# Router operations over both token tiles at once, overflow table beside the gather, first expert round peeled

### What does this kernel compute?

```python
def moe_swiglu(h, w_router, w1, w3, w2):
    logits = jnp.einsum('bnd,de->bne', h, w_router, preferred_element_type=jnp.float32)
    top_val, top_idx = lax.top_k(logits, TOP_K)
    gates = jax.nn.softmax(top_val, axis=-1)
    combine = jnp.einsum('bnk,bnke->bne', gates,
                         jax.nn.one_hot(top_idx, N_EXPERTS, dtype=jnp.float32)).astype(h.dtype)
    out = jnp.zeros_like(h)
    for e in range(N_EXPERTS):
        out = out + combine[..., e:e + 1] * swiglu(h, w1[e], w3[e], w2[e])
    return out
```

### What was edited?

The one-hot masks of both tiles and both choices are made by one operation, and G is made straight from the positions before the gates are. The overflow table is made with few wide operations between G and the low parts of the first tokens. ScalarE and GpSimd split the first three weight units before and during the router. Round 0 stands ahead of the loop, without the scatter and the addition of zeros; GTR and GS need no zeros any more. In the constants `PEEL_MADE` is 4 and `pos` uses PSUM bank 0.

```diff
+            for c in range(RING):
+                pool.wait_ge(e_hi, c + 1)
+                pool.tensor_tensor(WLO[:, c, :], RAW[:, c, :], WHI[:, c, :].bitcast(F32),
+                                   ALU.subtract).then_inc(e_lo, 1)
             pool.memset(ACC[:], 0.0).then_inc(acc, 1)
-
-            pool.memset(GTR[:].bitcast(F32), 0.0).then_inc(gt_ready, 1)
-            pool.memset(GS[:], 0.0).then_inc(gs_ready, 1)
...
             norm_root(3)
+            for c in range(RING):
+                act.wait_ge(raw_in[c], RAW_BASE[c] + 16)
+                wait_full(act, ("rg o", KD - 1))
+                act.activation(WHI[:, c, :], RAW[:, c, :], ACT.Copy).then_inc(e_hi, 1)
...
-            gathered((4, 8))
-            transposed((12, 16))
-            act.wait_ge(rounds_ready, 1)
-            rounds = act.value_load(EXI[0:1, 15:16], min_val=N_EXP, max_val=MAX_ROUNDS)
-            with act.Fori(0, rounds) as r:
-                for c in range(3):
-                    hi_e(r, 0, c, round_at(r - 1, (M_JU[5] + J_MADE * (NJ - 2), M_U40, M_U41)[c]))
-                out_hi(r)
+            gathered((1, 2))
+            transposed((3, 4))
+
+            def expert_act(r, at):
...
+            expert_act(0, first_at)
+            act.wait_ge(rounds_ready, 1)
+            rounds = act.value_load(EXI[0:1, 15:16], min_val=N_EXP - 1, max_val=MAX_ROUNDS - 1) + 1
+            with act.Fori(1, rounds) as r:
+                for c in range(3):
+                    hi_e(r, 0, c, round_at(r - 1, (M_JU[5] + J_MADE * (NJ - 2), M_U40, M_U41)[c]))
+                out_hi(r)
+                expert_act(r, lambda n: round_at(r, n))
             out_hi(rounds)
...
+            dve.memset(RP[:], -1.0).then_inc(rg_cols, 1)
+            dve.memset(RG[:], 0.0).then_inc(rg_cols, 1)
+            dve.memset(EX[:], 0.0).then_inc(rg_cols, 1)
+            IOTA8 = IOTA[:, 0:N_EXP]
+            dve.tensor_copy(SRC[:, 4, :], IOTA8).then_inc(rg_cols, 1)
...
-            dve.wait_ge(rt_exp, 1)
-            step(dve.tensor_scalar(GV[:, :, 2:3], GV[:, :, 1:2], 1.0, None, ALU.add))
-            step(dve.reciprocal(GV[:, :, 2:3], GV[:, :, 2:3]))
-            step(dve.tensor_tensor(GV[:, :, 3:4], GV[:, :, 1:2], GV[:, :, 2:3], ALU.mult))
-            IOTA8 = IOTA[:, 0:N_EXP]
-            for t in range(2):
-                step(dve.tensor_scalar(MK1[:, t, :], IOTA8, IXF[:, t, 0:1], None, ALU.is_equal))
-                step(dve.tensor_scalar(MK2[:, t, :], IOTA8, IXF[:, t, 1:2], None, ALU.is_equal))
-                step(dve.tensor_tensor(SEL[:, t, :], MK1[:, t, :], MK2[:, t, :], ALU.add))
-                step(dve.tensor_scalar(MK1[:, t, :], MK1[:, t, :], GV[:, t, 2:3], None, ALU.mult))
-                step(dve.scalar_tensor_tensor(CMB[:, t, :], MK2[:, t, :], GV[:, t, 3:4], MK1[:, t, :],
-                                              ALU.mult, ALU.add))
-            assert c[0] == SEL_STEPS
+            tops = [P, 2, 2, N_EXP]
+            step(dve.tensor_tensor(MK[:], IOTA8.unsqueeze(1).unsqueeze(1).broadcast_to(tops),
+                                   IXF[:, :, 0:2].unsqueeze(3).broadcast_to(tops), ALU.is_equal))
+            dve.tensor_tensor(SEL[:], MK[:, :, 0, :], MK[:, :, 1, :], ALU.add).then_inc(sel_ready, 1)
...
-            step(dve.memset(RP[:], -1.0))
-            step(dve.memset(RG[:], 0.0))
             wait_full(dve, "pos")
-            dve.tensor_copy(POS[:], bank("pos")[:, 0:24].rearrange("p (a e) -> p a e", a=3)).then_inc(pos_ready, 1)
-            dve.wait_ge(pos_ready, 1)
-            FAR = 8192.0
+            dve.wait_ge(sel_ready, 1)
+            step(dve.scalar_tensor_tensor(SRC[:, 0:2, :], bank("pos")[:, 0:16].rearrange("p (a e) -> p a e", a=2),
+                                          1.0, SEL[:], ALU.add, ALU.mult))
+            step(dve.tensor_scalar(SRC[:, 0:2, :], SRC[:, 0:2, :], -1.0, None, ALU.add))
             for t in range(2):
-
-                step(dve.scalar_tensor_tensor(POS[:, t, :], POS[:, t, :], FAR, SEL[:, t, :], ALU.add, ALU.mult))
-                step(dve.tensor_scalar(POS[:, t, :], POS[:, t, :], -FAR, None, ALU.add))
-                step(dve.tensor_copy(RP[:, t, 0:N_EXP], POS[:, t, :]))
-                step(dve.tensor_copy(RG[:, t, 0:N_EXP], CMB[:, t, :]))
-            pick(slice(0, 1))
-            step(dve.memset(EX[:], 0.0))
-            step(dve.tensor_copy(EX[:, 0:N_EXP], IOTA8))
-
-            step(dve.tensor_scalar(OVR[:, 0, :], POS[:, 2, :], float(SLOTS), None, ALU.is_gt))
-            step(dve.tensor_tensor_scan(OVR[:, 1, :], ONES[:, 0:N_EXP], OVR[:, 0, :], 0.0, ALU.mult, ALU.add))
-            step(dve.tensor_scalar(EX[:, 15:16], OVR[:, 1, N_EXP - 1:N_EXP], float(N_EXP), None, ALU.add))
-            dve.tensor_copy(EXI[:], EX[:]).then_inc(rounds_ready, 1)
-            step(dve.tensor_tensor(OVR[:, 1, :], OVR[:, 1, :], OVR[:, 0, :], ALU.subtract))
-            for n in range(MAX_OVER):
-                step(dve.scalar_tensor_tensor(OVR[:, 2, :], OVR[:, 1, :], float(n), OVR[:, 0, :],
-                                              ALU.is_equal, ALU.mult))
-                col = N_EXP + n
-                for src, dst in ((POS[:, 0, :], RP[:, 0, col:col + 1]), (POS[:, 1, :], RP[:, 1, col:col + 1]),
-                                 (CMB[:, 0, :], RG[:, 0, col:col + 1]), (CMB[:, 1, :], RG[:, 1, col:col + 1]),
-                                 (IOTA8, EX[:, col:col + 1])):
-                    step(dve.tensor_tensor(OVR[:, 3, :], OVR[:, 2, :], src, ALU.mult))
-                    step(dve.tensor_reduce(dst, OVR[:, 3, :], AX.X, ALU.add))
-            step(dve.tensor_scalar(RP[:, :, N_EXP:N_EXP + MAX_OVER], RP[:, :, N_EXP:N_EXP + MAX_OVER],
-                                   -float(SLOTS), None, ALU.add))
-            dve.tensor_copy(EXI[:, N_EXP:N_EXP + MAX_OVER], EX[:, N_EXP:N_EXP + MAX_OVER]).then_inc(rt_done, 1)
-
-            dve.wait_ge(rt_done, 1)
-            rounds = dve.value_load(EXI[0:1, 15:16], min_val=N_EXP, max_val=MAX_ROUNDS)
-
-            def lo_e(r, j, c):
-
-                dve.wait_ge(e_hi, r * EXP_UNITS + 6 * j + c + 1)
-                dve.tensor_tensor(WLO[:, c % RING, :], RAW[:, c, :], WHI[:, c % RING, :].bitcast(F32),
-                                  ALU.subtract).then_inc(e_lo, 1)
+                dve.tensor_scalar(G[:, t, :], IOTA, SRC[:, t, 0:1], None, ALU.is_equal).then_inc(g_ready, 1)
+            dve.tensor_scalar(OVR[:, 0, :], bank("pos")[:, 16:24], float(SLOTS), None,
+                              ALU.is_gt).then_inc(pos_ready, 1)
+            dve.wait_ge(rt_exp, 1)
+            step(dve.tensor_scalar(GV[:, :, 2:3], GV[:, :, 1:2], 1.0, None, ALU.add))
+            step(dve.reciprocal(GV[:, :, 2:3], GV[:, :, 2:3]))
+            step(dve.tensor_tensor(GV[:, :, 3:4], GV[:, :, 1:2], GV[:, :, 2:3], ALU.mult))
+            step(dve.tensor_tensor(MG[:], MK[:], GV[:, :, 2:4].unsqueeze(3).broadcast_to(tops), ALU.mult))
+            dve.tensor_tensor(SRC[:, 2:4, :], MG[:, :, 0, :], MG[:, :, 1, :], ALU.add).then_inc(rg_cols, 1)
...
+            dve.wait_ge(pos_ready, 1)
+            dve.tensor_tensor_scan(OVR[:, 1, :], ONES[:, 0:N_EXP], OVR[:, 0, :], 0.0, ALU.mult,
+                                   ALU.add).then_inc(ov_step, 1)
+            dve.wait_ge(rg_cols, 5)
+            dve.wait_ge(ov_step, 1)
+            dve.tensor_scalar(EX[:, 15:16], OVR[:, 1, N_EXP - 1:N_EXP], float(N_EXP - 1), None,
+                              ALU.add).then_inc(ov_step, 1)
+            dve.wait_ge(ov_step, 2)
+            dve.tensor_tensor(OVR[:, 1, :], OVR[:, 1, :], OVR[:, 0, :], ALU.subtract).then_inc(ov_step, 1)
+            dve.tensor_copy(EX[:, 0:N_EXP], IOTA8).then_inc(ov_step, 1)
+            dve.tensor_copy(RP[:, :, 0:N_EXP], SRC[:, 0:2, :]).then_inc(ov_step, 1)
+            dve.tensor_copy(RG[:, :, 0:N_EXP], SRC[:, 2:4, :]).then_inc(ov_step, 1)
+            dve.wait_ge(ov_step, 6)
+            for n in range(MAX_OVER):
+                dve.scalar_tensor_tensor(OMK[:, n, :], OVR[:, 1, :], float(n), OVR[:, 0, :], ALU.is_equal,
+                                         ALU.mult).then_inc(ov_step, 1)
+            dve.wait_ge(ov_step, 6 + MAX_OVER)
+            each = [P, MAX_OVER, 5, N_EXP]
+            dve.tensor_tensor(OPR[:], OMK[:].unsqueeze(2).broadcast_to(each), SRC[:].unsqueeze(1).broadcast_to(each),
+                              ALU.mult).then_inc(ov_step, 1)
+            dve.wait_ge(ov_step, 7 + MAX_OVER)
+            dve.tensor_reduce(ORS[:], OPR[:], AX.X, ALU.add).then_inc(ov_step, 1)
+            dve.wait_ge(ov_step, 8 + MAX_OVER)
+            over = slice(N_EXP, N_EXP + MAX_OVER)
+            dve.tensor_scalar(RP[:, :, over], ORS[:, :, 0:2].rearrange("p n t -> p t n"), -float(SLOTS), None,
+                              ALU.add).then_inc(ov_step, 1)
+            dve.tensor_copy(RG[:, :, over], ORS[:, :, 2:4].rearrange("p n t -> p t n")).then_inc(ov_step, 1)
+            dve.tensor_copy(EX[:, over], ORS[:, :, 4]).then_inc(ov_step, 1)
+            dve.wait_ge(ov_step, 11 + MAX_OVER)
```

(173 more changed lines are left out.)

### What does the profiler show before the change?

One profiled execution on the slowest core, in us unless ns is written; L12 is line 12 of the kernel. 1 busy time (PEld: TensorE's weight loads), 2 busy tenths in 40 slices (PEclk: granted clock), 3 DMA queues, 4 the chain that ended last, 5 costly groups with the idle time before them and its releaser, 6 DMA issues.

```text
span 2038.8 us, 24325 instructions
## 1 busy us (share of the span) xinstructions
PE 1845.8 (91%) x8270; PEld 1422.7 (70%) x8270; DVE 1428.4 (70%) x1339; ACT 1121.1 (55%) x1049; POOL 176.8 (9%) x172
## 2 busy tenths in 40 slices
PE   4778888699999996976699999999999999999997
PEld 1534436588888874866588888888888888888885
DVE  2766664633323337798888888888888888888885
ACT  3434443322222224655476777777777777777774
POOL 2121110200000003432200000000000000000000
PEclk8889989899999997988799999999999999999998
DMA  8154453032322222122499898998989989899892
GB/s 318 63 206 166 165 227 145 21 103 92 110 98 84 98 96 77 68 84 93 162 344 364 328 366 328 341 365 332 364 326 355 364 320 364 325 355 364 318 365 112
DMA packets 65979, 467.68 MB, mean 229 GB/s; under 512 B 7184, under 2 KB 8336, under 8 KB 10896
## 3 DMA queue, kind: packets, MB, share of 16 engines
q1 hardware_dynamic: 58496, 414.70, 53.9%
q0 software_dynamic: 7440, 52.43, 6.8%
HBM read 466.05 MB, written 1.05 MB: 229 GB/s over the span
## 4 chain that ended last, share of the span: by engine, by line
issue 58%; PE 24%; DVE 11%; ACT 4%; DMA 2%; POOL 1%; POOLq 0%; DVEq 0%; ACTq 0%
PE PS L1475 6%; PE PS L1477 6%; PE PS L1476 6%; DMA RAW<-ada_w 2%; DVE WLO L954 2%; DVE RAW L1026 2%; PE PS L1504 2%; DVE RSTD L1122 1%; PE PS L1633 1%; PE PS L1653 1%; PE PS L1632 1%; POOL HLO L581 1%; DVE UC L1250 1%; DVE RAW L1277 1%; PE PS L1512 1%
## 5 line engine op out<-in xcount | busy, mean ns | idle before, releaser
L1404 DVE TENSOR_TENSOR WLO<-RAW,WHI 128x2048 fp32r<-128x2048 f32 x336 | 771.6, 2303 | 134.6 <-ACT WHI L880 133.0
L880 ACT ACTIVATE WHI<-RAW 128x2048 fp32r<-128x2048 f32 x336 | 643.5, 1918 | 190.8 <-PE PS L1477 92.7
L1475 PE MATMUL PS<-WHI,HHI 128*128 128x512 f32 x896 | 360.5, 402 | 6.2 <-DVE WLO L1404 6.2
L1476 PE MATMUL PS<-WLO,HHI 128*128 128x512 f32 x896 | 354.7, 396 | 0.0
L1477 PE MATMUL PS<-WHI,HLO 128*128 128x512 f32 x896 | 354.1, 395 | 0.0
L1475 PE MATMUL PS<-HHI,WHI 128*128 128x512 f32 (+1 forms) x576 | 223.1, 387 | 40.2 <-DVE HLO L1016 35.1
L1477 PE MATMUL PS<-HHI,WLO 128*128 128x512 f32 (+1 forms) x576 | 220.7, 383 | 0.0
L1476 PE MATMUL PS<-HLO,WHI 128*128 128x512 f32 (+1 forms) x576 | 219.2, 381 | 0.0
L1475 PEld LDWEIGHTS PS<-WHI,HHI 128*128 128x128 f32 x896 | 168.8, 188 | 46.5 <-issue 6.3
L1477 PEld LDWEIGHTS PS<-WHI,HLO 128*128 128x128 f32 x896 | 168.8, 188 | 40.8
L1476 PEld LDWEIGHTS PS<-WLO,HHI 128*128 128x128 f32 x896 | 168.9, 189 | 37.7
(11 more groups left out here) (285 smaller groups left out, 2399.3 us busy)
## 6 DMA issues: line engine op xcount, KB each, us to landing
RAW<-moe_w SPq DMA_DIRECT2D x336, 1024.0 KB, 5.4
RAW<-ada_w POOLq DMA_DIRECT2D x48, 1024.0 KB, 6.6
RAW<-w_units SPq DMA_DIRECT2D x46, 1024.0 KB, 4.9
RAW<-w_units SPq DMA_DIRECT2D x12, 832.0 KB, 4.3
X<-x_t POOLq DMA_DIRECT2D x1, 2048.0 KB, 14.0
RAW<-w_units SPq DMA_DIRECT2D x2, 640.0 KB, 3.8
out<-ACC SPq DMA_DIRECT2D x1, 1024.0 KB, 4.5
CONST<-consts SPq DMA_DIRECT2D x1, 832.0 KB, 4.7
```

The lines of the kernel that those rows point to most:

```text
L880: act.activation(WHI[:, c % RING, :], RAW[:, c, :], ACT.Copy).then_inc(e_hi, 1)
L1404: dve.tensor_tensor(WLO[:, c % RING, :], RAW[:, c, :], WHI[:, c % RING, :].bitcast(F32), ALU.subtract).then_inc(e_lo, 1)
L1475: pe.matmul(out, whi, mhi, start=first, stop=False)
L1476: pe.matmul(out, whi, mlo, start=False, stop=False)
```

### How long did it take before?

| what | value |
|---|---|
| time, median of 3 runs | 2042.32 us (2039.11 to 2043.27) |
| span of the profiled execution | 2038.8 us |
| TensorE busy | 1845.8 us (91%) |
| VectorE busy | 1428.4 us (70%) |
| ScalarE busy | 1121.1 us (55%) |
| GpSimd busy | 176.8 us (9%) |
| 965 to 985 us (router): TensorE busy, granted clock | 9.81 of 20 us, 0.81 |
| 985 to 1005 us (router, gather, first splits): TensorE busy, granted clock | 11.79 of 20 us, 0.59 |
| 1025 to 1150 us (expert rounds): TensorE busy, granted clock | 124.37 of 125 us, 1.00 |

### What did the forecast say?

The start of the first expert product was taken to bound the kernel, as TensorE is busy from then on. 2042.3 - 2.0 at the start - 1.8 for the scatter gave 2038.5 us, range 2029 to 2046.

### Did it help?

New time over old: 0.9958, so close to no change.

The changed kernel takes 2033.18 us (median of 20 runs, 2027.76 to 2042.05), the kernel before 2042.39 us in the same comparison. The ratio is 0.9958, with a 95% interval of 0.9949 to 0.9968: 8.6 us less (0.0042 x 2042.4; interval 6.5 to 10.4).

A forecast was written before the change was run, and what follows sets the result against it.

The forecast's parts named there:

- the hold of VectorE by GpSimd at the start: In the router: GpSimd's three subtractions, 4 to 5 us each, let VectorE's short steps in only between them; G near 992.5.
- The first of the stated terms: Start of the experts: first expert product near 999 instead of 1001.2, taken as 2.0 us less.
- The second term: Peeled first round: one scatter fewer on TensorE, 1.8 us less.
- the saved router time: Ahead of G: about twenty small operations of 0.2 us dropped, 4.4 us less.
- upper case of 9.7 us at the start: First expert product could start at 991.5, 9.7 us earlier, most of it expected to be lost again.
- The rival: Router: GpSimd needs 6.2 us a unit, holds VectorE until 993.5; first product 1006, end 2046 us; slower by over 0.2%: 0.20.

### Why was the prediction right in its range and short in its sum?

The forecast was 2038.5 us, 3.8 us less than before, from two terms: 2.0 us at the start of the experts and 1.8 us for a dropped scatter. The change took 8.6 us off. The direction and the range held, and so did the hold of VectorE by GpSimd at the start. The sum missed the largest term, 4.7 us. Without it the total would have looked right, as the changed kernel took 2037.4 us with its buffers 32 bytes further on, but partly by luck: of the two terms the first was too large and the second too small, 0.7 and 3.35 us where 2.0 and 1.8 had been forecast.

- **The main cause of the measured gain is where two buffers lie, and the forecast did not have it.** The router's new tensors moved GTHI and GTLO, the operands that TensorE loads as weights in the down projection, from 32 bytes past a multiple of 64 to a multiple of 64. The stretch after the first block of products shrank by 4.7 of 8.7 us in the profiles, with no change to its instructions. 24 of the down projection's products in a row took 5.60 us before and 5.50 us after in most places. Padding alone, 800 unused bytes in the kernel before, took it to a ratio of 0.9971 (5.9 us; 4.8 us in its profile); 32 unused bytes in the changed kernel put 4.3 us back in its profile, 3.5 us by the ratios. With GTHI alone moved by 32 bytes the 24 products took 5.60 us, with GTLO alone 5.55.
- **The first of the stated terms, a first product 2.0 us earlier, was 0.7 us.** The reason was in the main the stated one. It had been forecast that GpSimd's three subtractions for the low parts of the first weight units, at 4 to 5 us each, would hold VectorE off; they took 4.5 us each, and a subtraction of one column on VectorE, 0.16 us elsewhere, took 3.86. Where the hold falls was off: the router was to start near 988, and on the time scale of the profile before it began at 980.6 and was then held inside, by a copy of 8 columns that took 2.85 us and ended at 986.75 and by that subtraction, which ended at 991.20. G, the one-hot matrix that takes a round's tokens, had been put at 992.5 and was at 993.35; the first product had been put at 999 and was at 1000.49. The 2.0 us did not follow from the forecast's own rows: before, ScalarE's last copy of the turned tokens ends 6.8 us after G starts (994.8 - 988.05), and with the 1 us of low parts that the forecast put behind it a G at 992.5 gives 1000.3, 0.9 us earlier than 1001.2 and not 2.0. With these low parts made on VectorE G came 8.1 us earlier, and the first product, with one of the low parts now ahead of it, 5.7 us earlier: that is the net cost of having them on GpSimd. The Trainium skill, page "SBUF — State Buffer", section "Who interferes with whom" and the terms ahead of it, calls the port pair of VectorE and GpSimd an exclusive lock held for the whole instruction, where the loser fully blocks; the ends at 986.75 beside GpSimd's 986.7, and at 991.20 beside 991.2, agree. The section adds that a VectorE instruction with one SBUF input outside the two-port modes does not contend, and the maximum over one SBUF row, at 0.17 us in the same stretch, agrees too.
- **The second term, 1.8 us for the scatter of zeros in round 0, was right but not all.** The stretch from the first expert product to the first transposes of the gated hidden part shrank by 3.35 us. Besides the 1.82 us of the scatter, TensorE ran none of its first products at half clock where before it had 7 and part of an eighth, worth 1.6 us; it had waited 0.85 us and not 6.20 ahead of them. The forecast put these at nothing. No run leaves out the peel alone, so this split is read from the traces.
- **That the saved router time is large without GpSimd was right.** The router and the table alone, with nothing peeled or split early, brought G 4.46 us forward, where 4.4 had been forecast from the small operations dropped ahead of it, the first product 5.6 us, and the kernel to a ratio of 0.9958, the same as the whole change (intervals 0.9940 to 0.9977 and 0.9949 to 0.9968). So the peeled round and the early splits, with their low parts on GpSimd, added nothing to it. The forecast's upper case of 9.7 us at the start was reached by neither kernel: with the low parts on VectorE it was 6.4 us against before.
- **The rival, GpSimd at 6.2 us a unit and an end at 2046 us, did not come.** That figure was four times the mean of GpSimd's subtractions of 512 columns, 1.55 us, and this mean holds waits for VectorE: two of them took 4.07 us beside a busy VectorE and 2.48 beside an idle one. 4.5 us was measured.

What stays open: why weights 32 bytes past a multiple of 64 cost time, as the records of the weight loads are equally long either way (187 or 188 ns). In the changed kernel one whole round (the second) still took 5.60 us for 24 of these products, and so did one round of the kernel with the low parts on VectorE, though the addresses were the good ones; the traces do not say what sets these rounds off. And no run isolates what the early splits on ScalarE cost: with the low parts on VectorE G came 18.56 us after the norm's reciprocal, with the router and the table alone 16.91.

### What carries over to other kernels?

A change that adds or removes small tensors also moves every buffer allocated behind them: where an engine is busy without a gap, compare the mean of untouched operations in both profiles and test with an unused tensor before crediting the edit. Work moved to GpSimd is not free for VectorE even where its result isn't awaited for long; ahead of a chain of short dependent operations, three subtractions of 4.5 us cost 5.7 us net; they made the chain 8.1 us longer and saved one low part ahead of the first product. And a gain ahead of TensorE's first product can be paid back in part in products at half clock, 2.8 of 5.7 us in the kernel with the low parts on VectorE, so count those too.

### What did the runs show of the hardware?

- Weights at 32 bytes past a multiple of 64 in SBUF made fp32r products of 512 columns slower: 24 of them took 5.60 us with GTHI off the multiple, 5.55 us with GTLO alone off it, and 5.50 us in most rounds with both on it. The weight loads themselves show 187 or 188 ns throughout.
- The number of products at half clock after a wait did not follow the length of the wait: 14 after 3.1 us, 14 after 5.5 us, 8 after 6.0 us, 7 after 6.2 us, and none after 0.85 us. The page "TensorE: Matmul & The Clock Gate" of the Trainium skill, section "Back-to-back issue gap", gives for the gap of a product of N columns taken by itself about N/1.2 ns cold and N/2.4 + 2.5 ns warm, that is 427 and 216 ns for 512; the 0.43 us here agrees with the first, and the 0.23 us, with a weight load for each product, lies above the second.
- A VectorE operation beside a GpSimd memset was held as well: in the changed kernel the cast of 16 columns took 1.29 us, 0.17 elsewhere, and ended at 992.96 with the memset of ACC (992.93). A subtraction of one column with both inputs in SBUF, beside the same memset at 991.59, took its usual 0.16 us. In the kernel before, the modulation of 3.01 us (the others took 0.72 to 0.81, the last 0.47) ended at 976.66, just behind that memset's end at 976.51.
